# A hybrid decoder layer: output projection and routing by pairs of token tiles, the last three stages as one, and expert up weights read in 8 KB runs

## The edit

The output projection now runs eight jobs, each two token tiles by 512 columns, so each weight is read and split twice. The finished rows of a job are transposed and multiplied with the router weights (times the norm's gain) while the next job runs, and the division by the root mean square is applied to the logits. The norm2 stage is gone, the router matmuls are out of the routing stage, the ranks of the tokens use fp32r operands, and the numbering of the extra items moves into the first expert turn; the first selection matrix is built at the end of the routing stage. The last three stages are one stage of eight jobs of the same shape, and half of the embedding, the gathering and the transposing run among the gate matmuls. Two adjacent rows of the up weights go to one partition, so a run in memory is 8 KB where it was 4 KB, and the transposes of the gathered rows read every second column.

```diff
-def output_projection(nc, mixed_dram, mixed_T, ring, x, x_rows, sums):
...
-def route(nc, C, hn_T, router_g, router_g_b, router_e, router_e_b, R, ahead):
...
+def output_projection(nc, C, mixed_dram, mixed_T, w_out, x, x_rows, norm_gain, router_g, router_g_b, router_e,
+                      router_e_b, root, logits):
...
+    SLOT, RING, DEEP = 2, 6, 4
+    JOBS = 2 * CB
+    STEPS = JOBS * KT
...
+        def tile(J, u):
+
+            return 2 * (J // CB) + u, J % CB
...
+            def turn(i):
+
+                J, n = divmod(i, 2)
+                pe.wait_ge(added, 2 * J + 2)
+                if i >= 2:
+                    pe.wait_ge(x_turned, i - 1)
+                for s in range(2):
+                    k = 4 * (J % CB) + 2 * n + s
+                    for u in range(2):
+                        ins = pe.transpose(ps[:, 4 + i % 2, (2 * s + u) * P:(2 * s + u + 1) * P],
+                                           x_rows[:, tile(J, u)[0], k * P:(k + 1) * P], C["ident"][:])
+                ins.then_inc(turned, 1)
+            def judge(i):
+
+                J, n = divmod(i, 2)
+                h = J // CB
+                wait_apart(pe, x_turned, i + 1)
+                for s in range(2):
+                    k = 4 * (J % CB) + 2 * n + s
+                    ins = pe.matmul(ps[64 * s:64 * s + 64, 6, h * 2 * P:(h + 1) * 2 * P], w_gain[:, k, :],
+                                    x_T[:, i % 2, s, :], start=(k < 2), stop=(k >= KT - 2))
+                ins.then_inc(judged, 1)
...
+            for j in range(STEPS):
+                J, k = divmod(j, KT)
+                pe.wait_ge(low, j + 1)
+                if J == 0:
+                    pe.wait_ge(act_low, k + 1)
+                if J == CB:
+                    pe.wait_ge(act_low, KT + k + 1)
+                for u in range(2):
+                    toks = slice((2 * (J // CB) + u) * P, (2 * (J // CB) + u + 1) * P)
+                    if k == 0 and J >= 2:
+                        pe.wait_ge(added, 2 * (J - 2) + u + 1)
+                    for m, (a, w) in enumerate(((act_h, w_h), (act_h, w_l), (act_l, w_h))):
+                        ins = pe.matmul(ps[:, 2 * (J % 2) + u, :], a[:, k, toks], w[:, j % DEEP, :],
+                                        start=(k == 0 and m == 0), stop=(k == KT - 1 and m == 2))
+                    if k == KT - 1:
+                        ins.then_inc(product, 1)
+                if k < KT - 1:
+                    ins.then_inc(multiplied, 1)
+                if J and k in (4, 5):
+                    turn(2 * J - 2 + k - 4)
+                if J and k in (7, 8):
+                    if J == 1 and k == 7:
+                        wait_apart(pe, router_ready, 1)
+                    judge(2 * J - 2 + k - 7)
+                if J == CB and k == 11:
+                    sum_halves(0)
+            turn(2 * JOBS - 2)
+            turn(2 * JOBS - 1)
+            judge(2 * JOBS - 2)
...
+            def cut(j):
+
+                if j >= STEPS:
+                    return
+                l, s = divmod(j, SLOT)
+                act.wait_ge(landed[l % RING], 16 * (l // RING + 1))
+                if j >= DEEP:
+                    wait_step(act, j - DEEP)
+                act.activation(w_h[:, j % DEEP, :], ring[:, l % RING, s, :], ACT.Copy).then_inc(high, 1)
...
+            v.wait_ge(squared, 2 * JOBS)
+            do(v.tensor_reduce(root[:].unsqueeze(2), sums[:], AX_X, ALU.add))
+            do(v.tensor_scalar(root[:], root[:], 1.0 / D, RMS_EPS, ALU.mult, ALU.add))
+            signal(v, v.reciprocal(root[:], root[:]), inverse, 1)
+            v.wait_ge(rooted, 1)
+            v.wait_ge(summed, 2)
+            for t in range(NT):
+                v.scalar_tensor_tensor(logits[:, t, :], ps[:, 7, t * 64:t * 64 + NL], root[:, t:t + 1], bias[:],
+                                       ALU.mult, ALU.add).then_inc(logits_ready, 1)
...
-            pe.wait_ge(sem["w_in"], 64)
-            for k in range(KT):
-                ins = pe.matmul(ps[0:NL, 0, :], w[:, k, :], hn_T[:, k, :], start=(k == 0), stop=(k == KT - 1))
-            ins.then_inc(sem["logits"], 1)
-            pe.wait_ge(sem["biased"], 1)
-            for t in range(NT):
-                ins = pe.transpose(ps[:, 1, t * NL:(t + 1) * NL], logits_T[:, t * P:(t + 1) * P],
-                                   C["ident"][0:NL, 0:NL])
-            ins.then_inc(sem["turned"], 1)
...
-            do(v.tensor_tensor(order[:], order[:], over[:], ALU.mult))
-            do(v.tensor_scalar(own_index[:], own_index[:], 1.0, None, ALU.add))
-            do(v.tensor_scalar(order[:], order[:], own_index[:, 0:1], None, ALU.is_equal))
-            do(v.tensor_tensor(over[:], order[:], expert_no[:].rearrange("p b e -> p (b e)"), ALU.mult))
-            signal(v, v.tensor_reduce(item[:], over[:], AX_X, ALU.add), sem["item_ready"], 1)
-            v.wait_ge(sem["item_turned"], 1)
-            do(v.tensor_copy(R["item_expert"][:], ps[0:1, 3, 0:P]))
+            for t in range(NT):
+                do.go(v.tensor_scalar(take[:, t, :], slot_at[:], slot_f[:, 0, t:t + 1], None, ALU.is_equal))
+            do.wait()
+            for t in range(NT):
+                do.go(v.scalar_tensor_tensor(take[:, t, :], slot_at[:], slot_f[:, 1, t:t + 1], take[:, t, :],
+                                             ALU.is_equal, ALU.add))
+            do.wait()
+            for t in range(NT):
+                do.go(v.tensor_scalar(take[:, t, :], take[:, t, :], R["root"][:, t:t + 1], None, ALU.mult))
+            do.wait()
...
-        self.up = w_up.rearrange("e (n k p) f -> e p n k f", p=P, k=4)
+        self.up = w_up.rearrange("e (n a p k) f -> e p n a (k f)", p=P, a=2, k=2)
...
-        sp.dma_start(self.w_u[:, n, :, :], self.up[ds(expert, 1), :, n, :, :].rearrange("e p k f -> (e p) k f")
-                     ).then_inc(self.up_in[n], 16)
+        sp.dma_start(self.w_u[:, n, :, :].rearrange("p (a k) f -> p a (k f)", a=2),
+                     self.up[ds(expert, 1), :, n, :, :].rearrange("e p a f -> (e p) a f")).then_inc(self.up_in[n], 16)
...
+                    block_rows = x_in[:, b * BANK:(b + 1) * BANK].rearrange("q (a p s) -> q a s p", a=2, s=2)
                     for k in range(4):
-                        ins = pe.transpose(ps[:, b, k * P:(k + 1) * P], x_in[:, b * BANK + k * P:b * BANK + (k + 1) * P],
-                                           C["ident"][:])
...
-                    choose(0, True)
-                    choose(1, False)
                     keep_x(0, 0)
                     keep_x(0, 1)
+                    choose(1)
+                    number_items()
...
-def combine(nc, C, R, y_dram, x_rows, sums, loads, emb):
+def layer_tail(nc, C, R, y_dram, x_rows, loads, ple_gate, ple_norm_g, out):
...
+    SLOT, RING, DEEP, Y, SIGS = 2, 4, 4, 3, 2
+    JOBS = 2 * CB
+    STEPS = JOBS * KT
...
+            for i in range(2 * CB):
+                embed(i)
+            for e in range(8):
+                turn(e)
+            for j in range(STEPS):
+                J, k = divmod(j, KT)
+                pe.wait_ge(low, j + 1)
+                if k % 4 == 0 and J % CB == 0:
+                    pe.wait_ge(x_low, 5 + k // 4 if J == 0 else 8 + k // 2 + 2)
+                for u in range(2):
+                    toks = slice(u * P, (u + 1) * P)
+                    if k == 0 and J >= 2:
+                        pe.wait_ge(gate, 2 * (J - 2) + u + 1)
+                    for m, (x, w) in enumerate(((x_h, w_h), (x_h, w_l), (x_l, w_h))):
+                        ins = pe.matmul(ps[:, 2 * (J % 2) + u, :], x[:, k, toks], w[:, j % DEEP, :],
+                                        start=(k == 0 and m == 0), stop=(k == KT - 1 and m == 2))
+                    if k == KT - 1:
+                        ins.then_inc(product, 1)
+                if k < KT - 1:
+                    ins.then_inc(multiplied, 1)
+                if 20 <= j < 36 and j % 2 == 0:
+                    embed(2 * CB + (j - 20) // 2)
+                if J == CB - 1 and k % 4 == 3:
+                    turn(8 + k // 2 - 1)
+                    turn(8 + k // 2)
+
+        def wait_step(eng, j):
+
...
+            def multiply(i):
+
+                t, c = gate_tile(i)
+                v.wait_ge(gate, i + 1)
+                if c == 0:
+                    v.wait_ge(ple_kept, CB * t + CB)
+                v.tensor_tensor(emb[:, t, cols(c)], emb[:, t, cols(c)], sig[:, i % SIGS, :], ALU.mult
+                                ).then_inc(gated, 1)
+
+            def gain(i):
+
+                t, c = gate_tile(i)
+                v.wait_ge(gate_squared, i + 1)
+                v.tensor_tensor(emb[:, t, cols(c)], emb[:, t, cols(c)], gain_rows[:, cols(c)], ALU.mult
+                                ).then_inc(gained, 1)
+
+            def finish_piece(n):
+
+                t, c = divmod(n // 2, CB)
+                tile = emb[:, t, cols(c)]
+                if n % 2 == 0:
```

(169 more changed lines are left out.)

476 lines of the change are left out of this document (353 added, 123 removed).

## The program it belongs to

```python
x = x + jnp.concatenate([sb, rw], axis=-1) @ w_out[i]
hn = rms_norm(x, ln2_g[i])
x = x + hier_moe(hn.reshape(B * S, D), router_g[i], router_g_b[i], router_e[i], router_e_b[i],
                 w_up[i], w_down[i]).reshape(B, S, D)
gate = jax.nn.sigmoid(rms_norm(x) @ ple_gate[i])
x = x + rms_norm((p[i] @ ple_proj[i]) * gate, ple_norm_g[i])
```

## Where the time went without the edit

| what | from the profile |
| --- | --- |
| time of the profiled execution, its span | 2696.09 us, 2694.4 us |
| output projection, first to last matmul | 1137.9 to 1320.2 us |
| norm2 transposes | 1325.7 to 1343.1 us |
| router matmuls; first logits on VectorE | 1349.6 to 1366.5 us; 1367.8 us |
| routing chain ends; first gather; first up matmul | 1394.3; 1400.8; 1414.8 us |
| last expert rows on their way | 2416.4 us |
| combine and norm3, up to the first gate matmul | 2421.1 to 2481.0 us |
| gate matmuls | 2481.0 to 2668.1 us |
| what follows the last gate matmul | 26.3 us |
| 800 us inside the expert stage | PE busy 755.3 us, DMA 415 GB/s |

### One profiled run, no edit

One profiled execution on the slowest core, in us unless ns is written; L12 is line 12 of the kernel. 1 busy time (PEld: TensorE's weight loads), 2 busy tenths in 40 slices (PEclk: granted clock), 3 DMA queues, 4 the chain that ended last, 5 costly groups with the idle time before them and its releaser, 6 DMA issues. The chain is left out here.

```text
span 2694.4 us, 39341 instructions
## 1 busy us (share of the span) xinstructions
PE 2430.2 (90%) x15858; PEld 1440.3 (53%) x15859; DVE 829.6 (31%) x1711; ACT 637.6 (24%) x982; POOL 443.3 (16%) x528
## 2 busy tenths in 40 slices
PE   6989987999999998699859999999999999988986
PEld 5767765766777766487723333333333333335875
DVE  3234441544344444233231112111111121115234
ACT  4147772233223223122200000000000000004132
POOL 2022223644454443000000000000000000001012
PEclk9999998999999999699969999999999999998998
DMA  6322231211111110242069999999999999975321
GB/s 229 107 63 70 70 63 45 69 46 43 42 42 44 49 44 3 86 171 87 2 230 365 415 414 415 414 414 415 415 415 414 414 414 414 414 291 214 94 78 63
DMA packets 220349, 545.64 MB, mean 203 GB/s; under 512 B 30568, under 2 KB 119400, under 8 KB 200296
## 3 DMA queue, kind: packets, MB, share of 16 engines
q1 hardware_dynamic: 213384, 510.91, 50.2%
q0 software_dynamic: 1728, 16.25, 1.7%
q10 hardware_dynamic: 5120, 16.78, 1.6%
HBM read 512.99 MB, written 30.93 MB: 202 GB/s over the span
## 5 line engine op out<-in xcount | busy, mean ns | idle before, releaser
L1861 PE MATMUL moe_ps<-moe_w_up,moe_x_T 128*64 128x512 f32 x2048 | 461.5, 600 | 53.2 <-DMA moe_w_up<-in_w_up 47.8
L1861 PEld LDWEIGHTS moe_ps<-moe_w_up,moe_x_T 128*64 128x64 f32 x2048 | 143.6, 138 | 364.6 <-issue 265.4
L1834 PE MATMUL moe_ps<-x_rows,moe_take 128*64 128x512 f32 x1056 | 242.3, 601 | 6.8 <-DVE moe_take L1946 6.8
L1882 PE MATMUL moe_ps<-moe_w_down,moe_hid_T 128*64 128x512 f32 x1024 | 232.2, 595 | 0.0
L969 PE MATMUL mix_ps<-norm_high,mix_w_high 128*128 128x512 f32 x432 | 198.6, 460 | 10.9 <-POOL mix_w_low L1481 9.5
L2009 POOL DMA_INDIRECT combine_y<-expert_rows,slot x8 | 12.2, 1526 | 1034.2 <-SPq L41 1026.2
L969 PE MATMUL mix_ps<-norm_low,mix_w_high 128*128 128x512 f32 x432 | 170.9, 396 | 0.0
L969 PE MATMUL mix_ps<-norm_high,mix_w_low 128*128 128x512 f32 x432 | 170.8, 395 | 0.0
L1956 DVE TENSOR_TENSOR moe_hid<-moe_sig,moe_ps 128x256 f32<-128x256 f32 x32 | 13.5, 421 | 496.9 <-ACT moe_sig L1902 496.9
L1834 PEld LDWEIGHTS moe_ps<-x_rows,moe_take 128*64 128x64 f32 x1056 | 74.0, 138 | 147.1 <-issue 147.1
L1882 PEld LDWEIGHTS moe_ps<-moe_w_down,moe_hid_T 128*64 128x64 f32 x1024 | 70.8, 137 | 133.1 <-issue 133.1
(11 more groups left out here) (362 smaller groups left out, 3967.5 us busy)
## 6 DMA issues: line engine op xcount, KB each, us to landing
moe_w_up<-in_w_up SPq DMA_DIRECT2D x128, 2048.0 KB, 25.4
moe_w_down<-in_w_down SPq DMA_DIRECT2D x64, 2048.0 KB, 21.9
mix_w_rkv<-in_w_in SPq DMA_DIRECT2D x52, 512.0 KB, 4.0
attn_w_qk<-in_w_in SPq DMA_DIRECT2D x16, 1024.0 KB, 5.7
out_weights<-in_w_out SPq DMA_DIRECT2D x16, 1024.0 KB, 5.6
expert_rows<-moe_y ACTq DMA_DIRECT2D x64, 256.0 KB, 6.5
gate_weights<-in_ple_gate SPq DMA_DIRECT2D x16, 1024.0 KB, 5.5
values_weights<-in_w_in SPq DMA_DIRECT2D x8, 1024.0 KB, 14.9
```

Of the source, the lines that this page charges most:

```text
L1834: ins = pe.matmul(ps[64 * c:64 * c + 64, 6 + b, :], take[:, t, :], x_rows[:, t, (2 * c + b) * BANK:(2 * c + b + 1) * BANK], start=(t == 0) ...
L1861: ins = pe.matmul(ps[64 * c:64 * c + 64, 2, :].rearrange("p (a f) -> p a f", a=2), x_T[:, k, :], cols[:, :, c, :], start=(k == 0), stop=(k ...
L1882: ins = pe.matmul(ps[64 * c:64 * c + 64, 4 + b, :], hid_T[:, f % 2, f // 2, :], w_d[:, n, s, (2 * c + b) * BANK:(2 * c + b + 1) * BANK], s ...
```

## On the chip

The edit saved 3.1% of the run time.

The kernel after takes 2610.47 us (median of four runs, 2607.58 to 2615.07), where the kernel before takes 2694.14. The ratio is 0.9692, with a 95% interval of 0.9675 to 0.9708, so 83.7 us or 3.1% less. The profiled execution of after took 2607.58 us, with a span of 2605.8.

The account below looks back on a forecast made before the run. Weight loads pace the experts; before them TensorE waits at barriers and on VectorE's chain. Savings of 34 us ahead, 10 inside and 25 after make 69, so 2625; with overlooked bubbles 2628 us, range 2604 to 2652.

Parts of the forecast that it names:

- 8 KB runs: In the experts: eight of a turn's twelve megabytes gain 1.7%, 0.3 us of 31.6, so 10 us over 32 turns.
- Output projection and routing: Ahead of the experts: norm2 and the router matmuls go, transposes and router steps come; 34 us less in sum.
- The transposes and router steps: In the output stage: 64 plain transposes and 16 router steps are added, some 17 us.
- The ranks in fp32r: In the routing ahead of the experts: fp32r ranks give back 4 us.
- the first gather followed the last slot number: Before the experts: selection built before the barrier and items moved away save 5 us of the wait before the first gather.
- the first up matmul followed that gather: At the start of the experts: the reordered first turn gives 2.5 us.
- the smaller first loads: Ahead of the experts: smaller first loads give some 4 us.
- Ahead of the gate matmuls: After the experts: with half of embedding and gathering ahead, gate matmuls start near 2447 instead of 2481.
- Between first and last gate matmul: In the gate stretch: 15 us of embedding and gathering and 4 us of transposes come in; end near 2651, not 2668.
- The forecast's own row: In the old gate stretch: 384 of the gate matmuls take 89.4 us.
- After the last gate matmul: At the kernel's end: two tiles instead of four are left, 8 us less.
- The feared reversal: Weights split twice: ScalarE and VectorE delay 256 steps by 0.3 us each, 77 us more, 2702 us; chance of slower 0.03.

## Looking back

### Why the prediction was right in its direction and too small in its size

2628 us was forecast, 66 us less, with a range of 2604 to 2652; 2610.5 was measured, 83.7 us less, inside the range but near its lower end. The main cause of the outcome: all three parts remove time from TensorE's path, and their gains add up within the noise. Put into the old kernel one at a time, the paired output projection with the router inside gave 34.4 us, the 8 KB runs 19.7 us, and the merged last stages 36.8 us, 90.9 us in sum. TensorE's time without work fell from 264.2 to 212.7 us, and its busy time from 2430.2 to 2393.1 us. (The two profiled executions lie 88.6 us apart, the medians 83.7.)

- **Output projection and routing: 34 us less forecast, 34.6 in the traces.** The transposes and router steps were put at 17 us among the projection's matmuls; the stretch of these matmuls grew by 19.2 us (182.3 to 201.5). In return the whole way from the last of them to the first step of the routing chain fell from 47.6 to 9.5 us. The ranks in fp32r gave 3.3 us, the first gather followed the last slot number by 3.5 instead of 9.3 us, and the first up matmul followed that gather by 11.2 instead of 14.0. With the smaller first loads the projection started 13.3 us after the time mixing instead of 17.1. Here the terms held closely. As written they add up to 32.7 us and not to the 34 that the forecast carried on, so a part of the agreement of the sum is luck.
- **8 KB runs: 10 us forecast, 16 to 20 measured; the mechanism was right and the size of this term was wrong.** The forecast took the rate of 8 KB runs from a single stretch of 7 us, 418 GB/s against 411 for 4 KB runs, and rounded the 0.36 us that this gives for a turn down to 0.3. Over 800 us with both kinds the old loads ran at 415, and with 8 KB runs alone at 422 to 423, so a turn went from 31.6 to 31.0 or 31.1 us, and 0.5 to 0.6 us over 32 turns are 16 to 20. The share of bytes would have shown it: if two thirds at 4 KB and one third at 8 KB make 415 on average and the former move at 411, the latter move at 423.
- **Ahead of the gate matmuls: start near 2447 instead of 2481, so 34 us less, forecast; 33.8 measured.** This term held, but not all its reasons did. It was put down to half of the embedding and gathering being moved among the gate matmuls. With all sixteen embedding products back in front of them, the gate matmuls began 14.2 us later and their stretch was 15.3 us shorter, and the way from the last store of expert rows to the end took 236.6 us instead of 237.7. Moving these products gave nothing, since TensorE has to do them anyway. Of the 33.6 us that this stretch lost between the two profiled executions, 17.2 are work that was only moved among the gate matmuls. Another 9.5 are TensorE's busy time that is gone (48.7 us before, 22.0 after), mainly the old transposing stage with its 17.3 us (from 2459.3 us on); the plain transposes that replace it take 4.7 us ahead of the gate matmuls and 3.5 among them. The last 6.9 are waiting, with one barrier and one stage less. These parts are read from the traces; no kernel was run for each, nor one with the other half of the gathering put back in front.
- **Between first and last gate matmul: the forecast added 17 us, measured were 6.1; this step failed.** The added work was sized a little high, 19 us against 17.2 (embedding products 8 times 1.72 us, transposes 4 times 0.87 us). What was overlooked was the stop that the old stage had between its two halves of 1024 columns, when all eight PSUM banks were full and had to be emptied. It took 15.1 us from the last matmul of the first half to the undisturbed run of the second, with only 21 matmuls in it; at the 0.23 us of the others these are 4.8 us, so the stop cost some 10.3 us (an estimate from these rows). In it TensorE stood still for 7.4 us. Of these, 4.0 us passed before the first bank was free: ScalarE split a weight (1.06 us), loaded a table (1.28) and computed the first sigmoid (0.61), and VectorE multiplied (0.70). The other 3.4 us were five waits for the banks behind it. With GpSimd's multiplication by the gain left out of the old kernel the stop took 12.3 us, so some 3 of the 10.3 us are the meeting of VectorE and GpSimd. The new stage, whose jobs alternate between two pairs of banks and where GpSimd does not multiply, stands still for 0.8 us in its whole stretch. The clock had a part as well. TensorE's granted clock was 1.00 in the new stretch, its 2.4 GHz level, and 0.98 in the old one: 0.55 in its first 5 us, behind 4.5 us in which TensorE waited for split weights, and 0.89 in the 15.1 us of the stop, that is, the 1.2 GHz level for a part of both. The forecast's own row had room for this: 384 of these matmuls in 89.4 us make 178.8 for all, where the old stretch took 187.1. By that row its terms end at 2645 us (2447, 178.8 and 19), and by the old stretch at 2653; the 2651 that it wrote follows from neither.
- **After the last gate matmul: 8 us less forecast, 12.0 measured.** Two tiles to finish instead of four was the right mechanism: the final scaling took 4.6 us instead of 9.1. Most of the rest is the queue at the end, which the term did not name: from the start of the last gate matmul to the end of the last multiply were 8.9 us before and 1.8 after. In the old stage a multiply started every 1.67 us while GpSimd multiplied by the gain. With GpSimd's multiplication left out of the old kernel, one started every 1.24 us, that queue took 5.7 us, and the kernel was 6.0 us faster, about half of it after the last gate matmul and half between the two halves. The Trainium skill, in "SBUF — State Buffer", section "Who interferes with whom", says that a VectorE instruction with two SBUF inputs contends with a GpSimd instruction that reads SBUF; the trace agrees, with 0.69 us for such a multiply alone and starts 1.67 us apart beside GpSimd.
- **The feared reversal** was that two engines which split every weight twice would hold up each of the 256 steps by 0.3 us. It did not come: in the gate stretch TensorE was busy for 191.7 of 192.5 us, with VectorE busy for 125.2 and ScalarE for 121.6, and in the output projection for 196.6 of 201.5 us. Over all 256 steps together these are 5.7 us of standing still, where the reversal needed 77.

The last point is read from this window view of the kernel after: length, busy us of TensorE, its weight loads, VectorE, ScalarE and GpSimd, each with the number of instructions, granted clock, DMA share, GB/s. The first row is the output projection, the others go from just before the last store of expert rows to the end.

```profile
1135.90:1337.40 201.50, 196.61 (x884) 154.10 (x884) 107.29 (x176) 103.95 (x200) 0.00 (x0) 0.98 0.59 193
2367.40:2398.40 31.00, 22.03 (x73) 11.79 (x74) 14.52 (x13) 11.30 (x20) 10.66 (x7) 0.89 0.76 271
2398.40:2590.90 192.50, 191.68 (x833) 153.09 (x831) 125.19 (x197) 121.57 (x227) 1.32 (x1) 1.00 0.59 194
2590.90:2605.80 14.90, 0.61 (x3) 0.19 (x1) 7.77 (x9) 4.27 (x8) 0.00 (x0) 0.69 0.34 141
```

The stop between the two halves in the kernel before begins with this wait, in the timeline of TensorE.

```profile
2574.41 0.77 PE L373 MATMUL gate_ps<-gate_w_high,x_high 128*128 128x512 f32 x1 [4.01 <-DVE emb L2099]
```

And this is the stop in the chain of waits: VectorE's multiplies that emptied the banks, between the two long stretches of gate matmuls.

```profile
2480.98 89.43 PE gate_ps L373 x384
...
2575.76 1.20 DVE emb L2099
2576.95 0.04 issue
2577.00 1.46 DVE emb L2099
2578.45 0.17 issue
2578.62 1.52 DVE emb L2099
2580.14 0.17 issue
2580.32 1.52 DVE emb L2099
...
2585.53 82.59 PE gate_ps L373 x363
```

Each 1.52 us is the same multiply that takes 0.69 to 0.70 us when GpSimd does not multiply.

What stays open: how much of the 36.8 us of the merged stages belongs to the alternating banks by themselves. That the stop cost some 10.3 us is read from the trace, and the run without GpSimd's multiplication settles only some 3 of them; no kernel was run that only alternates between the banks.

### What to carry to other kernels

When a stage that fills all PSUM banks before it empties them is replaced by jobs on two alternating sets, count the stop that goes as well as the work that comes, and ask which engines meet while the banks are emptied. Shifting work from ahead of a busy stretch of TensorE into it gained nothing for the embedding products, which TensorE has to do all the same; what gains is work and waiting between stages that go away. Before a row's time is used in a sum, compare it with the whole stretch: 178.8 us by the row and 187.1 in the trace would have led to the stop. A rate that 32 turns multiply wants a long stretch of the trace: over 7 us it was short by 4 to 5 GB/s, and that was a third to a half of the term.

### What was not expected of the hardware

- Weight loads from HBM still gained from longer runs above 4 KB: 414 to 415 GB/s with two thirds of the bytes in 4 KB runs, 422 to 423 with all in 8 KB runs, at a DMA share of 1.0 in both.
- Transposes that read every second column of float32 in SBUF were hardly slower: eight took 1.22 us instead of 1.09, and in the mean 296 ns instead of 280.
- VectorE's multiply of two SBUF operands (128x512, float32) took up to 1.52 us beside GpSimd's multiply and 0.69 to 0.70 without.
